# Sixteen experts of a decoder step: gate and up products with the weights held fixed, and an expert's output right behind its gates

**Profile.** How to read it: one execution, slowest core, us unless ns; L and a number is a source line. 1 busy time by engine, 2 the same in 40 slices (tenths; PEclk the granted TensorE clock), 3 DMA queues, 4 the chain that set the end, 5 groups by cost and what they waited for, 6 DMA issues and landing times.

```text
span 571.1 us, 6753 instructions
## 1 busy us (share of the span) xinstructions
PE 550.5 (96%) x2562; PEld 342.4 (60%) x2562; DVE 212.7 (37%) x528; ACT 167.1 (29%) x326; POOL 98.1 (17%) x116
## 2 busy tenths in 40 slices
PE   6999999999999999999999998999999999999984
PEld 5677755544454555565444445777767777776741
DVE  2443476523123332426333765622223223212138
ACT  6332596612112232222223254111212111211132
POOL 3016000115000000003100201423232323232100
PEclk8899999999999999999999999999999999999998
DMA  9999977899500000059510339899999999999574
GB/s 268 356 331 363 317 280 318 307 388 336 207 1 0 0 0 2 0 217 351 165 61 37 90 115 353 233 337 333 344 322 353 352 346 329 340 353 346 106 203 167
DMA packets 73636, 133.15 MB, mean 233 GB/s; under 512 B 4154, under 2 KB 49634, under 8 KB 71554
## 3 DMA queue, kind: packets, MB, share of 16 engines
q1 hardware_dynamic: 59008, 99.36, 50.4%
q0 software_dynamic: 9536, 28.75, 18.3%
q10 hardware_dynamic: 5058, 4.58, 2.4%
HBM read 117.47 MB, written 18.35 MB: 238 GB/s over the span
## 4 chain that ended last, share of the span: by engine, by line
PE 90%; DVE 5%; ACT 2%; issue 1%; DMA 1%; ACTq 0%
PE psum L725 85%; PE psum L728 6%; DVE arena L2214 1%; DMA hy<-in_c_sample_dram 1%; DVE x L2219 1%; ACT arena L1373 1%; ACT L1373 0%; DVE arena L2272 0%; DVE arena L2133 0%; ACT uT L1373 0%; ACTq L1613 0%; ACT hy L1373 0%; DVE uT L1795 0%; DVE arena L2317 0%; ACT ss L1373 0%
## 5 line engine op out<-in xcount | busy, mean ns | idle before, releaser
L725 PE MATMUL psum<-ring,arena 128*128 128x256 f32 (+1 forms) x640 | 171.7, 424 | 2.3 <-DVE arena L2272 1.8
L725 PEld LDWEIGHTS psum<-ring,arena 128*128 128x128 f32 x640 | 119.2, 190 | 39.5 <-issue 27.1
L725 PE MATMUL psum<-ring,uT 128*128 128x512 f32 (+1 forms) x384 | 126.5, 522 | 0.0
L1373 ACT ACTIVATE arena<-psum 128x512 f32<-128x512 f32 (+6 forms) x111 | 51.0, 480 | 226.0 <-PE psum L725 209.1
L725 PEld LDWEIGHTS psum<-ring,uT 128*128 128x128 f32 (+1 forms) x384 | 56.5, 172 | 60.1 <-issue 55.8
L725 PE MATMUL psum<-uT,ring 128*128 128x288 f32 x256 | 66.5, 417 | 1.3 <-ACT uT L1373 1.3
L725 PEld LDWEIGHTS psum<-uT,ring 128*128 128x128 f32 x256 | 48.8, 194 | 18.0 <-issue 5.1
L728 PEld LDWEIGHTS psum<-con,arena 128*128 128x128 f32 (+1 forms) x295 | 36.3, 147 | 19.9 <-issue 13.5
L728 PE MATMUL psum<-con,arena 128*128 128x128 f32 (+1 forms) x295 | 43.1, 284 | 3.3 <-DVE arena L1788 1.8
L1373 ACT ACT_TABLE_LOAD x33 | 42.3, 1283 | 3.1 <-issue 2.1
L2317 DVE TENSOR_TENSOR arena<-arena,psum 128x256 f32<-128x256 f32 x16 | 6.7, 422 | 93.2 <-ACT arena L1373 93.2
(11 more groups left out here) (214 smaller groups left out, 430.6 us busy)
## 6 DMA issues: line engine op xcount, KB each, us to landing
ring<-in_w_mod_dram SPq DMA_DIRECT2D x24, 1024.0 KB, 10.3
ring<-in_w_exp_gate_dram SPq DMA_DIRECT2D x16, 1024.0 KB, 9.7
ring<-in_w_exp_up_dram SPq DMA_DIRECT2D x16, 1024.0 KB, 16.3
ring<-in_w_exp_down_dram SPq DMA_DIRECT2D x16, 1024.0 KB, 10.4
ring<-in_w_in_dram SPq DMA_DIRECT2D x10, 1024.0 KB, 11.7
ring<-in_w_out_dram SPq DMA_DIRECT2D x4, 1024.0 KB, 21.4
f_dram<-in_consts_dram POOLq DMA_DIRECT2D x1, 3072.0 KB, 19.5
arena<-in_state_ret_dram POOLq DMA_DIRECT2D x6, 512.0 KB, 5.6
```

The source lines that it names most:

```text
L725: return nc.tensor.matmul(out, lhsT, rhs, start=first, stop=last)
L1373: return nc.scalar.activation(out, src, func, **kw).then_inc(done, 1)
```

**Timings so far.**

- median of three runs: 571.22 us (571.02 to 573.0)
- the profiled execution's own time: 573.08 us
- its span, first to last instruction: 571.1 us
- TensorE busy with matmuls: 550.5 us, 96% of the span
- TensorE's weight loads: 342.4 us, 60%
- VectorE, ScalarE, GpSimd busy: 212.7, 167.1, 98.1 us
- chain that ended last, share of TensorE: 90%
- mean granted TensorE clock: 0.986

**Reference program.**

```python
gates = jnp.sum(jax.nn.one_hot(expert_id, N_EXPERTS, dtype=F32)
                * (p_g[:, None] * top_w)[..., None], axis=1)
h = jax.nn.silu(jnp.einsum('nd,edf->nef', xf, w_g)) * jnp.einsum('nd,edf->nef', xf, w_u)
out = jnp.einsum('nef,efd->nd', h * gates[..., None], w_d)
```

**Patch.** Gate and up products swap their operands. A 128 x 128 block of the weights is the fixed operand, and the 128 turned tokens stream past. There are 32 products of 128 columns where there were 16 of 256. The result comes out with inner columns on the partitions, which is what `expert_out` needs. `turn_hidden`, its two transposes and ScalarE's copy behind it are gone, and VectorE writes `hT` itself, in two multiplications of 128 columns. Gate goes to bank 0, the halves of up to banks 1 and 6, with a semaphore count after gate and after each half of up. `expert_out(e)` now follows `expert_in(e)`, `turn_input(e+1)` and `slot_tokens(e+3)` in the same round of the loop for all experts, and its loops are exchanged: per inner half k both column halves. ScalarE's and VectorE's loops are put in the matching order. GpSimd adds an expert's rows one round earlier. A gate slot of the ring is free after the gate product, not after both. `new_state` counts each of its four operations.

```diff
             elif kind in ("wg", "wu"):
-                used[p] = (s_in, a + 1)
+                used[p] = (s_in, 3 * a + (1 if kind == "wg" else 3))
...
-                    if e >= 4:
-                        add_rows(e - 4)
+                    if e >= 3:
+                        add_rows(e - 3)
...
                 def expert_in(e):
...
                     if e >= 1:
-                        pe.wait_ge(s_hte, e)
+                        pe.wait_ge(s_hs, e)
+                        pe.wait_ge(s_hm, FT * e)
+                    for w, outs in ((wg, (bank[0][:, 0:P], bank[0][:, P:FE])),
+                                    (wu, (bank[1][:, 0:P], bank[6][:, 0:P]))):
+                        if e == 0 and w is wu:
+                            pe.wait_ge(s_snew, 4)
+                        for m, out in enumerate(outs):
+                            for k in range(KT):
+                                last = mm(out, w[:, k, m * P:(m + 1) * P], xgT[e % 2][:, k, :],
+                                          k == 0, k == KT - 1)
+                            if w is wu or m == FT - 1:
+                                last.then_inc(s_in, 1)
+
+                def expert_out(e):
...
                     for k in range(FT):
-                        last = turn(bank[6][:, k * P:(k + 1) * P], hg[e % 2][:, k * P:(k + 1) * P])
-                    last.then_inc(s_ht, 1)
+                        pe.wait_ge(s_hm, FT * e + k + 1)
+                        for c in range(2):
+                            last = mm(bank[4 + c][:], hT[e % 2][:, k * P:(k + 1) * P],
+                                      wd[:, k, c * 512:(c + 1) * 512], k == 0, k == FT - 1)
...
-                    if 0 < e < NE - 2:
-                        expert_out(e - 1)
-                    turn_hidden(e)
-                expert_out(NE - 1)
+                    expert_out(e)
...
-                    v.tensor_tensor(out=hg[e % 2], in0=hb[e % 2], in1=bank[e % 2][:, FE:2 * FE],
-                                    op=ALU.mult).then_inc(s_hm, 1)
+                    for m, up in enumerate((bank[1], bank[6])):
+                        dve.wait_ge(s_in, 3 * e + m + 2)
+                        o = slice(m * P, (m + 1) * P)
+                        v.tensor_tensor(out=hT[e % 2][:, o], in0=hb[e % 2][:, o],
+                                        in1=up[:, 0:P], op=ALU.mult).then_inc(s_hm, 1)
```

More of the change, by code:

```diff
@@ L701, in add_rows @@
                         .then_inc(s_ost[e % 2], 16)
-                for e in range(NE + 3):
+                for e in range(NE + 2):
                     if 0 < e < NE:
@@ L1236, in turn_input @@
                     last.then_inc(s_xgT, 1)
[L1238 to L1250, removed]
                 def expert_in(e):
@@ L1256, in expert_in @@
                     pe.wait_ge(s_xgTd, e + 1)
[L1257 to L1263, removed]
-                                expert_out(e - 1)
-                            last = mm(bank[e % 2][:, j * FE:(j + 1) * FE], xgT[e % 2][:, k, :],
-                                      w[:, k, :], k == 0, k == KT - 1)
@@ new lines, in expert_out @@
+                def expert_out(e):
+                    wd = weights(pe, ("wd", e, 0)).rearrange("p (k n) -> p k n", n=D)
+                    if e >= 1:
+                        pe.wait_ge(s_eoa, e)
+                        pe.wait_ge(s_eod, e)
+                    for k in range(FT):
+                        pe.wait_ge(s_hm, FT * e + k + 1)
+                        for c in range(2):
+                            last = mm(bank[4 + c][:], hT[e % 2][:, k * P:(k + 1) * P],
+                                      wd[:, k, c * 512:(c + 1) * 512], k == 0, k == FT - 1)
+                            if e == NE - 1 and k == FT - 1 and c == 0:
+                                last.then_inc(s_down, 1)
+                    last.then_inc(s_down, 1)
@@ L1725, in _ @@
                 for e in range(NE):
-                    if e >= NE - 2:
-                        take_out(e - 1)
-                    act.wait_ge(s_in, e + 1)
+                    act.wait_ge(s_in, 3 * e + 1)
                     if e >= 2:
-                        act.wait_ge(s_hm, e - 1)
-                    f(hb[e % 2], bank[e % 2][:, 0:FE], ACT.Silu, s_hs)
+                        act.wait_ge(s_hm, FT * (e - 1))
+                    f(hb[e % 2], bank[0][:, 0:FE], ACT.Silu, s_hs)
                     if e + 1 < NE:
                         take_input(e + 1)
[L1734 to L1740, removed]
+                    take_out(e)
                 f(softp[:, 0, 0:1], eps[:, 0:1], ACT.Sqrt, s_act)
@@ L2051, in new_state @@
                     part = s0[h % 2][:, 4 * n:4 * n + 4, :].rearrange("p b e -> p (b e)")
-                    last = v.scalar_tensor_tensor(out=part, in0=part, scalar=GAMMA_STEP[h],
-                                                  in1=bank[b], op0=ALU.mult, op1=ALU.add)
-                last.then_inc(s_snew, 1)
+                    v.scalar_tensor_tensor(out=part, in0=part, scalar=GAMMA_STEP[h], in1=bank[b],
+                                           op0=ALU.mult, op1=ALU.add).then_inc(s_snew, 1)
             for t in range(TILES):
@@ L2334, in _ @@
                         take_last(e + AHEAD - NE)
-                take_out(NE - 1)
+                    take_out(e)
                 def add_rest(i, t):
```

26 lines of the change are left out of this document (7 added, 19 removed).

**Outcome.** Change in run time: -0.54%.

The changed kernel takes 567.44 us (median of 8 runs, 566.52 to 569.28), beside 570.79 us for the kernel before (8 runs, 569.34 to 573.0): a ratio of 0.9946, 95% interval 0.9926 to 0.9966. A second comparison on another occasion gave 0.9962 [0.9947, 0.9976]. It is faster, by about half a per cent. The profiled execution took 567.37 us with a span of 565.3.

A forecast was written before the change was run, and what follows sets the result against it. TensorE was taken as the bound (busy 96% of the span, 90% of the chain). Transposes -3.5, waits -3.5 and inner products +4.0 sum to -3.0 us, from the 571.22 median to 568.2 us; range 566.8 to 572.2.

The forecast's parts named there:

- transposes of the hidden block: Expert stage, TensorE: two transposes per expert removed, 16 times 0.22 us, all on the chain: -3.5 us.
- waits: TensorE's idle time at the expert loop's ends (rounds 0 and 14, last expert) all goes: -3.5 us.
- inner products: Gate and up products: 64 records of 128 columns at 0.112 us, 7.16 instead of 6.91 us per expert: +4.0 us.
- output products: Products of expert_out: same number and shape, exchanged loops leave 3.52 us; 0 to +0.1 us, counted as 0.
- the mixer's run: 16 records of 128 columns in the earlier trace's mixer, 0.112 us each, taken as the new gate and up products' pace.
- the mixer's run of 24: 24 such records in the mixer, 0.120 us each; at that pace gate and up products would cost +12.3 us.
- the rival of short streams: Gate and up products run slower than in the mixer; at 0.120 us per record the time is 576.4 us; 9%.
- Weights: Weight loads into the ring: no cost, with some 12 us to spare before the stage needs the last ones.
- The end: After the last output product: final sums follow as before, VectorE waits for TensorE, not for reloaded rows; nothing.
- The rival of the reload: SyncE's reload after expert 14's row-add could come late, first final sums slipping by up to 1.8 us: 570.0 us; 12%.

The follow-up runs named there:

- that run: The changed kernel with the ring's slots of gate and up weights given free at the end of the next expert's inner products: 577.11 us, stage 193.85 us.

**Why the prediction was right, point by point.**

Times per group, start to start, of the two profiled executions, give the terms of the sum:

| term | predicted | measured |
|---|---|---|
| transposes of the hidden block | -3.5 | 16 x 0.218 = -3.49 |
| waits | -3.5 | -3.27 |
| inner products | +4.0 | +3.62 |
| output products | 0 | +0.20 |
| sum | -3.0 | -2.94 |

The sum is nearer than its terms: errors of 0.4, 0.2 and 0.2 us cancel to 0.06, and that is luck.

*Inner products.* The pace was 7.144 / 64 = 0.1116 us, where the mixer's run gave 0.112. The term was sized 0.4 too high: a round's change is 7.144 - 6.909 = 0.235, not 0.25, and in rounds 1 and 15 the kernel before had 0.07 of restart behind a wait in its inner products, which is gone with the wait. The 0.120 of the mixer's run of 24 came back in none of the 16 runs of 64, with the DMA engines full beside them; so the rival of short streams fell.

*Waits.* All went. The first output product of expert 0 stands 366.85 - 358.62 = 8.23 us behind its first inner one, against 8.2 predicted. In expert 15 the second half product was there 0.49 us behind the inner products (at most 0.7 predicted), 1.27 ahead of the product that needs it instead of 1.0, and 0.8 ahead of that product's load, which I had left out. The term came out 0.2 lower because I had counted work as waiting. Of the 9.00 us of round 0, 0.07 were restart in expert 0's own inner products, and the changed kernel has it too: 365.84 - 358.62 = 7.22 instead of 7.14. Expert 14's round has a ninth transpose, of 64 rows; the nine take 530.53 - 529.36 = 1.17 where I counted 1.00. The first three rows answer to the earlier trace rows:

```profile
358.62 7.38 PE L723 MATMUL psum<-arena,ring 128*128 128x128 f32 x64 [1.00 <-DVE arena L2250]
...
365.84 1.04 PE L726 MATMUL psum<-con,arena 128*128 128x128 f32 x8
...
366.85 3.68 PE L723 MATMUL psum<-ring,arena 128*128 128x512 f32 x8
...
529.36 1.24 PE L726 MATMUL psum<-con,arena 128*128 128x128 f32 x9
530.53 3.70 PE L723 MATMUL psum<-ring,arena 128*128 128x512 f32 x8
```

*Output products.* Costed at nothing, they took 0.20 more. 0.10 of it is expert 14's, which now follow the 64-row transpose (534.06 - 530.53 = 3.53 instead of 3.43); 0.08 is one more round, the first, in which they stand behind the fp16 products; the rest is expert 15's exchanged loops.

*Weights.* No wait came, as forecast, but the reason was too simple. I read the 12 us of margin from the end of the stage, where the DMA share falls to 0.48. In the rounds before, the engines are full, and what is lost ahead of them is made up only in small part: that run lost 7.7 us by a release a round later, so the spare time was some 2 us and not 12. The forecast held, which fits a change that frees no slot later than before. The 3.6 us that gate loads win by it are worth nothing: put back, they cost nothing. What the earlier release of the down slots is worth was not tried by itself.

*The end.* The row-add went out 8.85 us ahead of the end of the output products, not 9.7, and landed after 6.1. So the reload, issued at 541.99, had 2.74 us and not 3.5. Its first rows landed 3.2 us later, near 545.2; VectorE's first final sum, at 545.93, waited 0.40 us, for TensorE. Before, it did wait for the reload, which I had overlooked, for I had looked at the second sum:

```profile
551.92 1.32 DVE L2348 TENSOR_TENSOR arena<-psum,arena 128x512 f32<-128x512 f32 x2 [0.59 <-DMA arena<-f_dram]
```

That wait is gone, and it was worth at most 0.1 us: from the first final sum on TensorE to the span's end are 20.6 us in both kernels. The rival of the reload fell.

*The size.* 568.2 us was forecast; 567.44 and 568.66 were measured. The first comparison's 3.35 us holds more than the stage, the second's 2.2 less. The forecast started from 571.22, the median of three runs; eight had 570.79, from which -3.0 gives 567.8.

**What to carry to other kernels.**

Exchanging the fixed and the streamed operand can take transposes off the chain, and it pays for that with more and shorter products, down to the pace of the load (0.112 us for 128 columns here). Ask of such a change less what it removes than which order it makes possible: work without a chain of its own can then stand in the gaps. Where two kernels differ by half a per cent, compare the stage that was changed, from its first to its last instruction, and look at the transfers in the middle of it, not at its end, for how much more it can give: here they allow some 7 us.

**What I had not expected of the hardware.**

The twelve profiles begin the expert stage between 357.85 and 361.39 us, and this spread arises in the first 50 us; from there to the expert stage the profiles keep their distance within 0.4 us. In the first pair the same product of the mixer starts at 49.20 us before and at 46.13 after, 3.07 apart, and the stage 2.77 apart. Of the kernel before and of the changed one, a window each (columns as above):

```profile
24.00:32.00 8.00, 8.00 (x58) 5.50 (x57) 0.85 (x4) 0.39 (x1) 1.83 (x3) 0.85 1.09 357
...
24.00:32.00 8.00, 8.00 (x62) 5.73 (x61) 2.50 (x10) 3.27 (x5) 2.67 (x4) 1.00 1.10 355
```

The granted clock is a mix of the two levels in the first window, 1.2 and 2.4 GHz, and the upper one in the second. Of the 12 profiles five had 0.84 to 0.90 from 24 to 32 us and began the expert stage at 360.1 to 361.4; seven had 0.97 to 1.00 and began it at 357.8 to 359.5. In the first pair the clock can explain half: twelve products of 288 columns took 27.91 - 23.25 = 4.66 us before and 24.83 - 21.75 = 3.08 after, and 1.50 us stood between the two kernels when they began. No run kept the clock up on purpose, so it isn't shown to be the cause of the whole spread.
